# 448 columns of tables and norm weights made on chip instead of loaded

## The chip, the cores and the metric

One Trainium2 chip, all eight NeuronCores, one launch. Each core has TensorE (matrix products), VectorE, ScalarE, GpSimd (POOL in the profile) and SyncE (SP), which issues nearly all DMAs. The metric is the device time of the slowest core in microseconds; every core runs the same program on its own inputs, and the cores don't exchange data while it runs.

## The reference

One decoder layer over 256 positions of width 2048, in float32. All matrices are dense.

```
u   = rms_norm(h, norm1_w)
mq, mk, mv, mo, mi, mf, aq, ak, av = split(u @ w_in)      # 6152 columns
mq, mk = silu(causal conv of width 4)                      # mLSTM group, 4 heads
hm  = rms_norm(mlstm(mq, mk, mv, cap(mi), cap(mf))) * sigmoid(mo)
qa  = rope(rms_norm(aq, q_norm_w));  ka = rope(rms_norm(ak, k_norm_w))   # 8 heads of 128
ha  = rms_norm(sum over 3 dilated windows of attention(qa, ka, av))
h   = h + concat(hm, ha) @ w_out
out = h + (silu(u2 @ w_gate) * (u2 @ w_up)) @ w_down,  u2 = rms_norm(h, norm2_w)   # 5632 wide
```

`rope` turns each head by cosines and sines of position times frequency, 64 of each for a position; `q_norm_w` and `k_norm_w` have 128 values each and are the same for all heads and positions.

## The kernel before

A core has one of four groups of 64 own positions (T) and one of two halves of the output columns. It computes keys over all 256 positions (S), in two tiles of 128 (NJ), of which the last 64 rows are its own, and everything else for its own 64.

**The stream.** All weights reach a core as pieces of 128 rows x 8192 bytes, 1 MiB each, in the order of use. SyncE issues them one after the other, each into one of 23 slots of the on-chip memory (`piece_at`, lines 466 to 505); before each issue it waits until the last user of the slot is done with it. A piece holds two chunks of two tiles of 128 x 512; a step `s` of every engine's program stands for one chunk. Blocks come in this order (PLAN): MK (steps 0 to 7), MQ (8 to 15), two blocks MO (16 to 31), AK, two AQ, AK, then the values, the output projection and the feed-forward.

**The small inputs.** Between the first pieces SyncE issues x in parts, then `par` (line 509, behind the third piece) and `con` (line 511, behind the fourth). `con` has 128 rows of 1120 float32 columns that depend only on shapes: the identity (`ident`), triangular masks, attention masks, two stacked 64 x 64 identities (`stack2`), and cosines and sines for the keys' two tiles (K_COSK, K_SINK) and, stacked twice, for the own 64 positions (K_COSQ, K_SINQ). `par` has 464 columns: norm weights, convolution weights, the gates' columns of w_in, and q_norm_w and k_norm_w, each repeated on all 128 rows. Both raise `fixed_landed` to 32 together.

**Where the tables are used.** VectorE multiplies cosines and sines by the norm weights into `rope_k` and `rope_q` (`rope_table`, lines 1208 to 1217, at step AK_END[0] - 2 = 38). `stack2` is the right-hand side of `turned_sums` (line 932): TensorE adds the two halves of a block's result and turns it, in the output projection; VectorE scales it once (at R2_AT + 1) for the feed-forward. `own_of` is the right half of `ident` and picks the own 64 rows of the second tile.

**Order of work.** Each engine has a program written out by hand, a loop over `s` in which stages stand at fixed steps; engines meet through semaphores. TensorE's stages of a step (`mixer_stages`) stand ahead of its chunk (`in_chunk`). A float32 operand of MK and AK is split into a high and a low part: ScalarE copies the high part (line 562), VectorE subtracts (line 1190), three steps ahead of TensorE (lines 774 to 776). The MO blocks run at line 858, the gates at line 961 (step 8), their rows at lines 974 and 975, feed-forward chunks at line 793. On ScalarE, lines 672 to 685 are the convolution's first tap and SiLU, 652 and 656 the gates' exponential and logarithm, 589 the sigmoid, 659 the gate rows' copy. On VectorE, line 1243 scales the gates' weights at step IN_CH - 2 = 6, and 1223 is the taps.

Of the kernel before, what the change touches and what calls it, by code (L numbers as in the profile page):

```python
# [8 lines left out]
ALU = mybir.AluOpType  # L9
# [3 lines left out]
P = 128  # L13
# [145 lines left out]
K_ID, K_LOW, K_UP = _take(P), _take(P), _take(NJ * T)  # L159
K_ABS, K_S2, K_CAP, K_KEEP, K_GATE = _take(S), _take(T), _take(NJ * 8), _take(NJ * MH), _take(8)  # L160
K_COSK, K_SINK, K_COSQ, K_SINQ = _take(NJ * 64), _take(NJ * 64), _take(64), _take(64)
K_ALL = _n[0]


C_N2, C_AN, C_MN, C_CW, C_CB, C_GB, C_QW, C_KW, C_WG = 0, 16, 24, 32, 64, 72, 80, 208, 336
C_ALL = C_WG + KD * 8


def constants(group):


    c = np.zeros((P, K_ALL), np.float32)
    r = np.arange(P)
    own = group * T + np.arange(T)
    c[:, K_ID:K_ID + P] = np.eye(P)
    c[:, K_LOW:K_LOW + P] = r[:, None] > r[None, :]
    s_all = (np.arange(S) + T * (group + 1) - S)[:, None]
    d = own[None, :] - s_all
    causal = (d >= 0) & (s_all >= 0)
    seen = (causal & (d <= 128)) * 1 + (causal & (d % 4 == 0)) * 1 + (causal & (d % 16 == 0)) * 1  # L180

    def by_tile(a):
        return a.reshape(NJ, P, a.shape[1]).transpose(1, 0, 2).reshape(P, NJ * a.shape[1])

    c[:, K_UP:K_UP + NJ * T] = by_tile(causal)


    c[:, K_ABS:K_ABS + S] = np.tile(np.where(seen.T > 0, np.log(np.maximum(seen.T, 1.0)) * AD ** 0.5, NEG), (2, 1))
    c[:, K_S2:K_S2 + T] = np.tile(np.eye(T), (2, 1))
    c[:, K_GATE:K_GATE + 8] = (r[:, None] % 32) == np.arange(8)[None, :]  # L190
    c[:, K_CAP:K_CAP + NJ * 8] = by_tile(GATE_CAP * (s_all >= 0) * np.ones((1, 8)))
    c[:, K_KEEP:K_KEEP + NJ * MH] = by_tile(-1.0 * (s_all >= 0) * np.ones((1, MH)))
    inv = (np.float32(10000.0) ** (-np.arange(0, AD, 2, dtype=np.float32) / np.float32(AD))).astype(np.float32)
    ang = (np.arange(S, dtype=np.float32)[:, None] * inv[None, :]).astype(np.float64)
    ang_all = ang[np.maximum(s_all[:, 0], 0)]
    for j in range(NJ):
        c[:, K_COSK + 64 * j:K_COSK + 64 * j + 64] = np.cos(ang_all[j * P:(j + 1) * P])
        c[:, K_SINK + 64 * j:K_SINK + 64 * j + 64] = np.sin(ang_all[j * P:(j + 1) * P])
    c[:, K_COSQ:K_COSQ + 64] = np.tile(np.cos(ang[own]), (2, 1))
    c[:, K_SINQ:K_SINQ + 64] = np.tile(np.sin(ang[own]), (2, 1))  # L200
    return c
# [7 lines left out]

def build(nc, xw, norm1, params, consts, weights, out):  # L210
    with ExitStack() as ctx:
# [23 lines left out]
        par = sb("par", [P, C_ALL])  # L235
        n1 = sb("n1", [P, KD])
        raw_own = sb("raw_own", [P, PIECE * COLS])
        area_a = sb("area_a", [P, A_SLOTS * PIECE * COLS])
# [74 lines left out]
        x_own = h_t[:, :, :, :].rearrange("p n k t -> p (n k) t")  # L313
        odd_sum = own_sb[0:T, :, :].rearrange("p n c -> p (n c)")
        total = mix[:, :, :].rearrange("p t c -> p (t c)")[0:T, 0:OWN_COLS]
        h_sq = hm[:, :, :].rearrange("p n d -> p (n d)")[:, 0:8 * T].rearrange("p (n k t) -> p n k t", n=2, k=4)
# [10 lines left out]
        lower = con[:, K_LOW:K_LOW + P]  # L327
        stack2 = con[:, K_S2:K_S2 + T]

# [26 lines left out]
        tile_hi, tile_lo, last_landed = sem("tile_hi"), sem("tile_lo"), sem("last_landed")  # L356
        n1_landed, fixed_landed, own_kept = sem("n1_landed"), sem("fixed_landed"), sem("own_kept")
        hi_ready, lo_ready, chunk_used = sem("hi_ready"), sem("lo_ready"), sem("chunk_used")
        padded, ident_ready = sem("padded"), sem("ident_ready")
# [51 lines left out]
        GATES_AT = MK_END  # L411
        Z_AT = SPREAD_AT + 1

        LOGF_AT = Z_AT + 10
# [137 lines left out]
        def _(act):  # L552
# [62 lines left out]
            def out_block(n):  # L615
# [4 lines left out]
                act.activation(own_sb[:, n % 2, :], bank[OUT_BANK[n]][:, :], ACT.Copy).then_inc(out_copied, 1)  # L620

            act.wait_ge(padded, 1)
            act.activation(unread, one, ACT.Copy)
# [5 lines left out]
            for s in range(FFN0):  # L629
# [14 lines left out]
                if s == SPREAD_AT + 1:  # L644
                    act.wait_ge(r_spread, 1)
                    act.activation(r_row[:, :], bank[6][:, 0:S + 1], ACT.Copy).then_inc(r_copied, 1)
                if s == Z_AT + 1:
                    act.wait_ge(g_z, 2)
                    act.activation(z, z, ACT.Tanh, scale=1.0 / GATE_CAP).then_inc(g_tanh, 1)
# [121 lines left out]
        def _(pe):  # L771
# [164 lines left out]
            def mixer_stages(s):  # L936
# [7 lines left out]
                if s == SPREAD_AT:  # L944
# [7 lines left out]
                    mm.then_inc(r_spread, 1)  # L952

                if s == GATES_AT:


                    pe.wait_ge(wg_ready, 1)
                    for q in range(KD // 4):
                        for i in range(4):
                            kt = 4 * q + i  # L960
                            mm = pe.matmul(bank[7][32 * i:32 * i + 32, 0:S], wg[:, 8 * kt:8 * kt + 32], x_in[:, kt, 0:S],
                                           start=q == 0, stop=q == KD // 4 - 1)
                    mm.then_inc(g_projected, 1)
# [161 lines left out]
            def output_stages(s):  # L1125
                for n in range(NB):
                    if s == OUT_END[n] + 1:

                        pe.wait_ge(out_copied, n + 1)

                        pe.wait_ge(*((a_out, 1) if n < 2 else (h_ready, n - 1)))
                        turned_sums(bank[6 + n % 2], own_sb[:, n % 2, :], stack2).then_inc(h_turned, 1)
# [42 lines left out]
        def _(dve):  # L1175
# [32 lines left out]
            def rope_table(dst, w0, cos, sin, tiles):  # L1208

                for k, (c, base) in enumerate(((0, cos), (64, sin), (64, cos), (0, sin))):  # L1210
                    w = par[:, w0 + c:w0 + c + 64]
                    if tiles > 1:
                        mm = dve.tensor_tensor(dst[:, k, :, :], con[:, base:base + 64 * tiles].rearrange("p (j d) -> p j d", j=tiles),
                                               w.unsqueeze(1).broadcast_to([P, tiles, 64]), ALU.mult)
                    else:
                        mm = dve.tensor_tensor(dst[:, k, :], con[:, base:base + 64], w, ALU.mult)
                settle(mm)
# [12 lines left out]
            def mixer_stages(s):  # L1230
# [9 lines left out]
                if s == IN_CH - 2:  # L1240
                    dve.wait_ge(fixed_landed, 32)
                    dve.wait_ge(padded, 3)
                    dve.tensor_tensor(wg_scaled, wg_raw, n1[:, :].unsqueeze(2).broadcast_to([P, KD, 8]), ALU.mult).then_inc(wg_ready, 1)

# [113 lines left out]
                if s == AK_END[0] - 2:  # L1358

                    dve.wait_ge(chunk_used, A_EARLY[1])  # L1360
                    rope_table(rope_k, C_KW, K_COSK, K_SINK, NJ)
                    rope_table(rope_q, C_QW, K_COSQ, K_SINQ, 1)
                for n in range(2):
# [99 lines left out]
            for s in range(FFN0, CHUNKS):  # L1463
# [5 lines left out]
                if s == R2_AT + 1:  # L1469
                    dve.wait_ge(h_root, 1)  # L1470
                    dve.tensor_scalar(sum_r2[:, :], stack2, r2, None, ALU.mult).then_inc(r2_ready, 1)
                for g in range(GROUPS):
# [105 lines left out]
```

## Time and profile before

| | us |
|---|---|
| median of three runs | 567.57 (566.86 to 568.58) |
| the profiled execution | 567.21 |
| its span, slowest core | 565.2 (cores 560.2 to 565.2) |
| TensorE busy | 459.0 (81%) |
| VectorE, ScalarE, GpSimd busy | 113.2, 102.1, 27.3 |
| moved by DMA | 186.09 MB, 329 GB/s over the span |

The page cuts the span into 40 slices of 14.1 us; a digit is a busy share in tenths. "Us to landing" counts from a DMA's issue to its last count, with all that was queued ahead of it. A core's DMAs run on 16 rings side by side; each of them carries 8 of a transfer's 128 rows, one packet a row, and one count at the end (packets under 512 B). The chain of waits is followed back from the last instruction; its shares were DMA 54%, TensorE 41%, VectorE 2%, ScalarE 1%. In a timeline, brackets give the engine's idle time before an instruction and what ended it.

### The profile page before, as it was taken

To read this page: it belongs to the slowest core of one execution; us is meant where nothing else is said; L and a number is where in the kernel's file an instruction comes from. 1 tells how busy PE (TensorE), PEld (TensorE's weight loads), DVE (VectorE), ACT (ScalarE), POOL (GpSimd) and SP (SyncE) were. 2 spreads that over 40 slices of the span, in tenths; PEclk is the share of its full clock that TensorE was granted. 3 is DMA by queue.
4 is the path that set the end of the run, shared out by engine and by line. 5 is a ranking of instruction groups with operands and counts; after the bars stand their busy time and mean duration, and the time that the engine had idled before them with its cause. 6 is when DMAs were issued, how large, how long until landed. Compare 5 with 4: busy or idle time off the path is not lost.

```text
span 565.2 us, 7141 instructions; the slowest of 8 cores (560.2 to 565.2 us)
## 1 busy us (share of the span) xinstructions
PE 459.0 (81%) x3082; PEld 252.7 (45%) x3082; DVE 113.2 (20%) x230; ACT 102.1 (18%) x188; POOL 27.3 (5%) x34
## 2 busy tenths in 40 slices
PE   4899899999999999999988676666666766657666
PEld 4899577877877857344322221212221222212122
DVE  3744553666343000120000000000000000000001
ACT  4741642443332212001000000000000000000000
POOL 0460000100100000120000000000000000000000
PEclk9999999999999999999998989999999899999999
DMA  7999999999999999999999999999999999999992
GB/s 211 337 344 337 322 343 347 344 336 342 337 334 343 350 331 345 333 343 330 339 348 343 327 346 339 342 346 340 337 337 341 339 340 331 339 348 346 335 306 93
DMA packets 27694, 186.09 MB, mean 329 GB/s; under 512 B 3216, under 2 KB 3856, under 8 KB 5648
## 3 DMA queue, kind: packets, MB, share of 16 engines
q1 hardware_dynamic: 27584, 185.58, 97.0%
q8 instruction: 24, 0.39, 0.3%
q10 hardware_dynamic: 80, 0.07, 0.0%
q14 instruction: 6, 0.05, 0.0%
HBM read 185.37 MB, written 0.26 MB: 328 GB/s over the span
## 4 chain that ended last, share of the span: by engine, by line
DMA 54%; PE 41%; DVE 2%; ACT 1%; SPq 1%; issue 0%; POOL 0%; DVEq 0%
DMA raw_late<-weights 24%; PE bank L793 13%; DMA raw_own<-weights 11%; PE bank L774 6%; DMA raw_b<-weights 6%; PE bank L775 6%; PE bank L776 6%; DMA raw_x<-weights 6%; DMA area_a<-weights 5%; PE bank L818 3%; PE bank L808 3%; DMA raw<-weights 2%; PE bank L1064 1%; PE bank L932 1%; DVE w_lo L1190 0%
## 5 line engine op out<-in xcount | busy, mean ns | idle before, releaser
L793 PE MATMUL bank<-raw_late,area_c 128*64 128x512 f32 x280 | 70.9, 626 | 29.3 <-DMA raw_late<-weights 29.3
L1478 DVE COPY area_e<-bank 128x512 f32<-128x512 f32 x11 | 7.6, 692 | 269.6 <-PE bank L793 269.6
L793 PE MATMUL bank<-raw_x,area_c 128*64 128x512 f32 x200 | 48.3, 600 | 14.8 <-DMA raw_x<-weights 14.7
L793 PEld LDWEIGHTS bank<-raw_late,area_c 128*64 128x64 f32 x280 | 19.3, 141 | 74.4 <-issue 43.8
L756 ACT ACTIVATE area_e<-bank 128x512 f32<-128x512 f32 x11 | 6.6, 597 | 252.1 <-PE bank L793 252.1
L793 PE MATMUL bank<-raw,area_c 128*64 128x512 f32 x160 | 38.4, 600 | 16.4 <-DMA raw<-weights 16.4
L793 PE MATMUL bank<-raw_b,area_c 128*64 128x512 f32 x120 | 29.4, 601 | 13.6 <-DMA raw_b<-weights 13.6
L793 PEld LDWEIGHTS bank<-raw_x,area_c 128*64 128x64 f32 x200 | 13.1, 137 | 43.7 <-issue 21.5
L793 PEld LDWEIGHTS bank<-raw,area_c 128*64 128x64 f32 x160 | 10.5, 137 | 41.5 <-issue 21.7
L793 PE MATMUL bank<-area_a,area_c 128*64 128x512 f32 x80 | 21.0, 646 | 9.2 <-DMA area_a<-weights 9.2
L774 PE MATMUL bank<-w_hi,u_store 128*128 128x512 f32 x64 | 26.1, 408 | 2.0 <-DVE w_lo L1190 2.0
L774 PE MATMUL bank<-u_store,w_hi 128*128 128x256 f32 x64 | 19.5, 305 | 9.7 <-DVE w_lo L1202 7.9
L776 PE MATMUL bank<-w_hi,u_store 128*128 128x512 f32 x64 | 25.1, 392 | 0.0
L775 PE MATMUL bank<-w_lo,u_store 128*128 128x512 f32 x64 | 25.0, 390 | 0.0
L793 PEld LDWEIGHTS bank<-raw_b,area_c 128*64 128x64 f32 x120 | 8.0, 136 | 31.4 <-issue 18.6
L1190 DVE TENSOR_TENSOR w_lo<-raw_x,w_hi 128x1024 fp32r<-128x1024 f32 x14 | 17.1, 1224 | 20.5 <-ACT w_hi L562 20.5
L932 PEld LDWEIGHTS bank<-sum_r,area_e 128*64 128x64 f32 x352 | 14.8, 138 | 11.5 <-issue 9.4
L775 PE MATMUL bank<-u_store,w_hi 128*128 128x256 f32 x64 | 19.2, 300 | 0.0
L562 ACT ACTIVATE w_hi<-raw_x 128x1024 fp32r<-128x1024 f32 x14 | 14.7, 1058 | 24.6 <-PE bank L776 19.4
L776 PE MATMUL bank<-u_store,w_lo 128*128 128x256 f32 x64 | 19.2, 299 | 0.0
L774 PEld LDWEIGHTS bank<-u_store,w_hi 128*128 128x128 f32 x64 | 13.4, 210 | 9.8 <-DVE u_store L1197 7.8
L536 POOL TENSOR_TENSOR seen<-seen 128x256 f32<-128x256 f32 x15 | 15.8, 1056 | 22.2 <-ACT seen L580 20.4
(242 smaller groups left out, 621.3 us busy)
## 6 DMA issues: line engine op xcount, KB each, us to landing
raw_x<-weights SPq DMA_DIRECT2D x45, 1024.0 KB, 32.8
raw<-weights SPq DMA_DIRECT2D x39, 1024.0 KB, 32.4
raw_late<-weights SPq DMA_DIRECT2D x39, 1024.0 KB, 33.4
raw_b<-weights SPq DMA_DIRECT2D x27, 1024.0 KB, 32.2
area_a<-weights SPq DMA_DIRECT2D x14, 1024.0 KB, 32.6
raw_own<-weights SPq DMA_DIRECT2D x7, 1024.0 KB, 33.1
raw_x<-xw SPq DMA_DIRECT2D x7, 256.0 KB, 10.9
area_c<-weights SPq DMA_DIRECT2D x1, 1024.0 KB, 22.7
```

The source lines that it names most:

```text
L536: pool.tensor_tensor(sum_sq, sum_sq, x_sq[:, kt % 3, :], ALU.add).then_inc(x_added, 1)
L562: act.activation(w_hi[:, i % DEPTH, :, :], chunk_at(c), ACT.Copy).then_inc(hi_ready, 1)
L756: act.activation(gate_sb, bank[ffn_bank(g, 0)][:, :], ACT.Copy).then_inc(gate_copied, 1)
L774: pe.matmul(ps, s_hi, m_hi, start=start, stop=False, skip_group_check=skip)
L775: pe.matmul(ps, s_hi, m_lo, start=False, stop=False, skip_group_check=skip)
L776: return pe.matmul(ps, s_lo, m_hi, start=False, stop=stop, skip_group_check=skip)
L793: mm = pe.matmul(ps[T * k:T * k + T, :], tile(k), w[:, k, :], start=start and T * k >= added, stop=stop, skip_group_check=added > 0)
L808: mm = pe.matmul(bank[MV_BANK][T * i:T * i + T, MV * k:MV * k + MV], seen_m[:, kt % SEEN, head:head + T], w[:, k, MV * i:MV * i + MV], sta ...
L818: mm = pe.matmul(bank[AV_BANK][T * i:T * i + T, AD * n:AD * n + AD], seen_a[:, kt % 2, T * head:T * head + T], w[:, n // 2, AD * (head % 4 ...
L932: mm = pe.matmul(ps[T * i:T * i + T, T * k:T * k + T], source[:, P * k + T * i:P * k + T * i + T], scale, start=True, stop=True)
L1190: dve.tensor_tensor(w_lo[:, i % DEPTH, :, :], chunk_at(c), w_hi[:, i % DEPTH, :, :].bitcast(F32), ALU.subtract).then_inc(lo_ready, 1)
L1478: dve.tensor_copy(up_sb, bank[ffn_bank(g, 1)][:, :]).then_inc(up_copied, 1)
```

## The change

Four tables no longer come from memory. `con` loses `stack2` and the own cosines and sines (192 columns), `par` loses the two spread norm weights (256 columns). In their place:

- a new input `head_norms` of 1 row x 256 columns (k_norm_w, q_norm_w). ScalarE issues its DMA as its first instruction, into a row of `mix` that is not yet in use;
- at step ROW_AT = MQ_END + 2 = 18 TensorE spreads that row over 128 partitions, as a product with a row of ones, into bank 4, and picks the own rows of the second tile's cosines and sines out of `con` by `own_of`, twice, side by side (four products of 64 columns); ScalarE copies the 384 columns to `rope_w` at step 19;
- VectorE adds the two halves of the identity into `stack2` at step 6, ahead of line 1243's work;
- `rope_table` reads `rope_w`, and waits once for it; TensorE waits for `stack_ready` ahead of each of the four turned sums of the output projection, VectorE once ahead of `sum_r2`.

The on-chip memory keeps its size: `rope_w` (384) and `stack2` (64) take the 448 columns.

```diff
-K_ABS, K_S2, K_CAP, K_KEEP, K_GATE = _take(S), _take(T), _take(NJ * 8), _take(NJ * MH), _take(8)
-K_COSK, K_SINK, K_COSQ, K_SINQ = _take(NJ * 64), _take(NJ * 64), _take(64), _take(64)
+K_ABS, K_CAP, K_KEEP, K_GATE = _take(S), _take(NJ * 8), _take(NJ * MH), _take(8)
+K_COSK, K_SINK = _take(NJ * 64), _take(NJ * 64)
...
-C_N2, C_AN, C_MN, C_CW, C_CB, C_GB, C_QW, C_KW, C_WG = 0, 16, 24, 32, 64, 72, 80, 208, 336
+C_N2, C_AN, C_MN, C_CW, C_CB, C_GB, C_WG = 0, 16, 24, 32, 64, 72, 80
+R_KW, R_QW, R_COSQ, R_SINQ, R_ALL = 0, 128, 256, 320, 384
...
+        norm_row = mix[0:1, :, :].rearrange("p t c -> p (t c)")[:, 512:512 + 2 * AD]
...
+            act.dma_start(norm_row[:, :], head_norms).then_inc(row_landed, 16)
             act.wait_ge(padded, 1)
...
+                if s == ROW_AT + 1:
+                    act.wait_ge(row_spread, 1)
+                    act.activation(rope_w[:, :], bank[4][:, 0:R_ALL], ACT.Copy).then_inc(rope_w_ready, 1)
...
+                if s == ROW_AT:
+                    pe.wait_ge(row_landed, 16)
+                    pe.wait_ge(padded, 1)
+                    pe.wait_ge(fixed_landed, 32)
+                    pe.matmul(bank[4][:, R_KW:R_KW + 2 * AD], one[0:1, :].broadcast_to([1, P]), norm_row[:, :], start=True, stop=True)
+                    for table, base in ((R_COSQ, K_COSK), (R_SINQ, K_SINK)):
+                        for i in range(2):
+                            mm = pe.matmul(bank[4][T * i:T * i + T, table:table + 64], own_of, con[:, base + 64:base + 128],
+                                           start=True, stop=True)
+                    mm.then_inc(row_spread, 1)
...
                         pe.wait_ge(out_copied, n + 1)
+                        pe.wait_ge(stack_ready, 1)
...
-                    w = par[:, w0 + c:w0 + c + 64]
+                    w = rope_w[:, w0 + c:w0 + c + 64]
...
-                        mm = dve.tensor_tensor(dst[:, k, :], con[:, base:base + 64], w, ALU.mult)
+                        mm = dve.tensor_tensor(dst[:, k, :], rope_w[:, base:base + 64], w, ALU.mult)
...
+                    dve.tensor_tensor(stack2, ident[:, 0:T], ident[:, T:P], ALU.add).then_inc(stack_ready, 1)
                     dve.tensor_tensor(wg_scaled, wg_raw, n1[:, :].unsqueeze(2).broadcast_to([P, KD, 8]), ALU.mult).then_inc(wg_ready, 1)
...
                     dve.wait_ge(chunk_used, A_EARLY[1])
-                    rope_table(rope_k, C_KW, K_COSK, K_SINK, NJ)
-                    rope_table(rope_q, C_QW, K_COSQ, K_SINQ, 1)
+                    dve.wait_ge(rope_w_ready, 1)
+                    rope_table(rope_k, R_KW, K_COSK, K_SINK, NJ)
+                    rope_table(rope_q, R_QW, R_COSQ, R_SINQ, 1)
...
                     dve.wait_ge(h_root, 1)
+                    dve.wait_ge(stack_ready, 1)
...
-                                 spread(igate_b), spread(fgate_b), spread(q_norm_w), spread(k_norm_w),
+                                 spread(igate_b), spread(fgate_b),
...
+            "head_norms": np.concatenate([k_norm_w.reshape(1, -1), q_norm_w.reshape(1, -1)], axis=1),
```

## Rows read from the trace of the kernel before

**Rows 1.** the profile page, parts 2, 3 and 6: 40 slices, main queue, issues

```profile
DMA  7999999999999999999999999999999999999992
GB/s 211 337 344 337 322 343 347 344 336 342 337 334 343 350 331 345 333 343 330 339 348 343 327 346 339 342 346 340 337 337 341 339 340 331 339 348 346 335 306 93
...
q1 hardware_dynamic: 27584, 185.58, 97.0%
...
raw_late<-weights SPq DMA_DIRECT2D x39, 1024.0 KB, 33.4
```

**Rows 2.** busy time by stage, core 7 (columns in the first row)

```profile
core 7: us, PE busy (x) PEld busy (x) DVE busy (x) ACT busy (x) POOL busy (x), PEclk, DMA share, GB/s
...
141.00:170.00 29.00, 29.00 (x220) 22.87 (x218) 10.87 (x22) 9.95 (x23) 1.63 (x1) 1.00 1.00 336
460.00:520.00 60.00, 38.39 (x202) 11.68 (x200) 1.36 (x3) 1.96 (x4) 0.00 (x0) 1.00 0.99 338
540.00:555.00 15.00, 10.14 (x72) 3.53 (x68) 1.12 (x2) 0.38 (x1) 0.00 (x0) 1.00 0.83 285
```

**Rows 3.** line 505, the piece issued at 148.5 us

```profile
L505 SPq DMA_DIRECT2D raw_late<-weights x1: 328/328/328, 148.5 to 148.5; - x1
...
DMA to landing us min/median/max: 11.2/11.2/11.2
```

**Rows 4.** span and mean granted clock, two of the eight cores

```profile
core 0: 561.0 us, clock 0.997
...
core 7: 565.2 us, clock 1.000
```

**Rows 5.** DMA of 18 to 20.5 us: packets, main queue

```profile
DMA packets 409, 0.78 MB, mean 314 GB/s; under 512 B 50, under 2 KB 178, under 8 KB 397
...
q1 hardware_dynamic: 409, 0.78, 98.3%
```

**Rows 6.** DMA of 200 to 220 us: packets, main queue

```profile
DMA packets 922, 6.73 MB, mean 337 GB/s; under 512 B 101, under 2 KB 101, under 8 KB 101
...
q1 hardware_dynamic: 921, 6.72, 99.3%
```

**Rows 7.** timeline of the end: the DMA issued by ScalarE

```profile
562.62 0.55 ACTq L768 DMA_DIRECT2D out<-mix  x1
```

**Rows 8.** timeline of the start: ScalarE's first work on x

```profile
4.36 0.51 ACT L569 ACTIVATE u_store<-raw_x,n 128x256 fp32r<-128x256 f32 x1 [2.13 <-DMA raw_x<-xw]
```

**Rows 9.** groups by form, TensorE, 30 to 70 us

```profile
L961 PE MATMUL bank<-raw_x,wg 128*32 128x256 f32 x32 | 1.9, 382 | 0.0
```

**Rows 10.** chain of waits: start us, us, what

```profile
240.08 0.47 PE bank L932 x16
```

**Rows 11.** tile con: ns min/median/max, starts, forms

```profile
L932 PE MATMUL bank<-con,own_sb x64: 219/222/270, 235.5 to 249.1; 128*64 128x64 f32 x64
...
L1216 DVE TENSOR_TENSOR area_a<-con,par x4: 216/218/226, 90.6 to 91.1; 128x64 f32<-128x64 f32 x4
```

**Rows 12.** timeline of TensorE, 54 to 75 us (idle time before, and its end)

```profile
62.73 0.27 PE L974 MATMUL bank<-con,small 128*4 128x128 f32 x1 [1.06 <-DVE area_e L1297]
...
71.80 0.47 PE L774 MATMUL bank<-w_hi,u_store 128*128 128x512 f32 x1 [2.94 <-DVE w_lo L1190]
```

**Rows 13.** groups by form, ScalarE

```profile
L604 ACT ACTIVATE area_e<-bank 128x512 f32<-128x512 f32 x1 | 0.6, 597 | 1.3 <-PE bank L818 1.3
```

**Rows 14.** timeline of ScalarE, 46 to 72 us

```profile
56.84 1.43 ACT L678 ACTIVATE raw_own<-raw_own,par 128x64 f32<-128x64 f32 x4
...
69.34 2.00 ACT L562 ACTIVATE w_hi<-raw_x 128x1024 fp32r<-128x1024 f32 x2 [4.61 <-DMA raw_x<-weights]
```

**Rows 15.** timeline of VectorE, 46 to 72 us

```profile
61.50 0.17 DVE L1294 TENSOR_TENSOR small<-small 128x8 f32<-128x8 f32 x1
```

**Rows 16.** timeline of all engines, 33 to 35.5 us

```profile
33.25 0.82 DVE L1243 TENSOR_TENSOR wg<-par,n 128x128 f32<-128x128 f32 x1
...
34.77 1.07 PE L961 MATMUL bank<-raw_x,wg 128*32 128x256 f32 x16
```

More of the change, by code:

```diff
@@ L188, in constants @@
     c[:, K_ABS:K_ABS + S] = np.tile(np.where(seen.T > 0, np.log(np.maximum(seen.T, 1.0)) * AD ** 0.5, NEG), (2, 1))
-    c[:, K_S2:K_S2 + T] = np.tile(np.eye(T), (2, 1))
     c[:, K_GATE:K_GATE + 8] = (r[:, None] % 32) == np.arange(8)[None, :]
@@ L198, in constants @@
         c[:, K_SINK + 64 * j:K_SINK + 64 * j + 64] = np.sin(ang_all[j * P:(j + 1) * P])
-    c[:, K_COSQ:K_COSQ + 64] = np.tile(np.cos(ang[own]), (2, 1))
-    c[:, K_SINQ:K_SINQ + 64] = np.tile(np.sin(ang[own]), (2, 1))
     return c
@@ L207, in mix_place, with build @@
     return 4 * (head // 2) + 2 * k + head % 2
-def build(nc, xw, norm1, params, consts, weights, out):
+def build(nc, xw, norm1, head_norms, params, consts, weights, out):
     with ExitStack() as ctx:
@@ L236, in build @@
         n1 = sb("n1", [P, KD])
+        rope_w = sb("rope_w", [P, R_ALL])
+        stack2 = sb("stack2", [P, T])[:, :]
         raw_own = sb("raw_own", [P, PIECE * COLS])
@@ L327, in build @@
         lower = con[:, K_LOW:K_LOW + P]
-        stack2 = con[:, K_S2:K_S2 + T]
         up_to = con[:, K_UP:K_UP + NJ * T].rearrange("p (j t) -> p j t", j=NJ)
@@ L357, in build @@
         n1_landed, fixed_landed, own_kept = sem("n1_landed"), sem("fixed_landed"), sem("own_kept")
+        row_landed, row_spread, rope_w_ready, stack_ready = sem("row_landed"), sem("row_spread"), sem("rope_w_ready"), sem("stack_ready")
         hi_ready, lo_ready, chunk_used = sem("hi_ready"), sem("lo_ready"), sem("chunk_used")
@@ L412, in build @@
         Z_AT = SPREAD_AT + 1
+        ROW_AT = MQ_END + 2
         LOGF_AT = Z_AT + 10
```

## The prediction

> **What bounds the kernel now.** I read the 40 slices first. The DMA row is at 9 in every slice but the first and the last, and the rate stays at 322 to 350 GB/s from the second slice to the thirty-eighth, whatever the engines do [rows 1]. Then the table by stage: the DMA share is 1.00 where TensorE is never idle (141 to 170 us, PE 29.00 of 29.00) and 0.99 where TensorE idles a third of the time (460 to 520 us, PE 38.39 of 60) [rows 2]. So one resource is full throughout, the 16 rings that bring in the 185 MB, and the engines work in its shadow; in the second half TensorE plainly waits for pieces.
>
> Two readings must hold for that to be the bound. First, the queue must never run dry. A piece of 1 MiB takes 1.0486 MB / 338 GB/s = 3.1 us of all rings, and the usual piece lands 32 to 33 us after its issue (medians), so about ten pieces are under way [rows 1]. The thinnest place is at 148.5 us, where SyncE had waited long for a slot: the piece issued there lands after 11.2 us [rows 3]. Less its own 3.1 us that leaves 8.1 us of older work on the ring that finishes last. Second, the end must hang on the last landing. It does: between 540 and 555 us the share falls to 0.83 [rows 2], which means that some rings have run out and the slowest one still works. The metric is the slowest core: core 7 needs 565.2 us and core 0 561.0 us for the same program and the same bytes [rows 4]. The profiled execution took 567.21 us, 2.0 us more than the span of its slowest core, and lies 0.36 us under the median of the three runs, 567.57. I work out a difference, and take it from either.
>
> **The change, part by part.** *Bytes that go.* con loses 192 columns (64 of the double identity, 64 own cosines, 64 own sines), par loses 256 (two norm weights spread over 128 partitions): 448 columns x 4 B x 128 rows = 229,376 B. Both are still one DMA of 128 rows, so each of 16 rings carries 8 rows of each as before, shorter ones: par 1856 to 832 B, con 4480 to 3712 B. What does a byte cost in a row? In 18 to 20.5 us, 409 packets kept the rings busy 98.3% of the time: 50 are under 512 B (counts, nearly free), 128 are the rows of par (1856 B), 219 are 2048 B and 12 are 8192 B [rows 5]. In 200 to 220 us, 921 packets of the queue filled 99.3%, 101 of them counts and the rest 8192 B [rows 6]. The second window gives 16 x 20 us x 0.993 / 820 = 387 ns for a row of 8192 B. The first gives (16 x 2.5 us x 0.983 - 12 x 0.387) / 347 = 100 ns for a row of 1977 B on average. The slope is (387 - 100) / (8192 - 1977) = 46 ns per 1000 B, with some 9 ns per row that stay. So a ring saves 8 x (1024 + 768) B x 0.046 ns = **0.66 us**, an estimate from these rows. The ends: nothing, if a row costs the same whatever its length; and 229,376 B at the 314 GB/s of the first window, 0.73 us, if nothing of a row's price is fixed. I take 0.66: between rows of 8192 and of 1977 B the price goes almost by length.
>
> These bytes stand in the queue ahead of the fourth and the fifth piece, on rings that are full from the second slice on [rows 1], so every later landing comes 0.66 us earlier, the last one too. The work behind the last landing is not touched.
>
> *A DMA that comes.* One row of 1 KB goes out on ScalarE's queue, ahead of the table load that opens its program. An issue on that queue takes 0.55 us [rows 7]. ScalarE has 2.13 us of idle time before its first real work at 4.36 us, which waits for the first tile of x [rows 8], so the issue costs nothing; without that cover it would cost 0.55. Its one row costs a ring at most what a row of 1977 B costs, 0.1 us, and at least nothing; I take 0.05, which is inside the rounding of the sum. It is needed at some 55 us.
>
> Here a rule of the Trainium skill speaks against the change: "DMA: Bandwidth & Descriptors", section "Anatomy of one DMA", puts a fixed price of about 2 us on any DMA, with bytes at 436 GB/s on top, so a transfer of 1 KB is nearly all overhead and cutting 229 KB out of two that remain saves 0.53 us by its rate. By its rate the sum would end at 567.57 - 0.53 + 0.05 = 567.1 us, and the 2 us would count if something waited for the new transfer. The trace shows no pause of that kind between queued transfers (rings 98.3% and 99.3% full [rows 5, 6]), and nothing waits for the new one for 50 us.
>
> *TensorE.* At step 18 (third chunk of the first output-gate block, near 55 us) it gets one product of 1 x 128 by 256 columns and four of 128 x 64 by 64 columns. Both tables have long landed by then, since line 1243 at 33.25 us waits for them [rows 16]. A float32 product is two instructions here: line 961 has 32 for its 16 products. Four of those stand side by side in the array and 32 take 1.9 us [rows 9], so one of 256 columns holds its part of the array for 4 x 1.9 / 32 = 0.24 us, and the wide product costs 0.48. The 64-column ones pass at 0.47 us for 16 instructions, as the turned sums do [rows 10], so eight cost 0.24. I take 0.7 us; below it could be half of that, if the two passes overlap; the upper end has each instruction end before the next, 2 x 0.382 + 8 x 0.222 = 2.5 us [rows 9, 11]. The cover: TensorE idles 1.06 us before line 974, waiting for VectorE, and 2.94 us before 71.80, where the first AK chunk's piece has landed at 69.34 us and is split by ScalarE and then VectorE [rows 12, 14]. That is 4.0 us against 2.5, or 3.3 once the piece comes 0.66 earlier. So at 71 us TensorE is again at the pace of the landing, and the work behind it starts earlier by the same 0.66 us. Without the cover it would add 0.7 to a stretch with 8.1 us of queue in hand, still nothing at the end.
>
> *ScalarE.* One copy of 128 x 384 out of PSUM: at most the 597 ns of 128 x 512 [rows 13], and at least nothing; I take 0.5, as three quarters of the columns plus something fixed. It stands behind line 678 and ahead of the logarithm's table load, in a run that is full from 56.84 us to 64.73; behind that run lie 4.61 us idle up to the split of the AK piece [rows 14]. Queued behind its wait are the logarithm, both SiLUs, the sigmoid and the copy of the gate rows. VectorE needs the logarithm at line 1294, which it reaches at 61.50 us straight from other work, with no idle time before it [rows 15], so TensorE's wait at 62.73 doesn't grow. Cost nothing; uncovered 0.5.
>
> *VectorE.* The sum of two identities, 128 x 64: 218 ns as at line 1216 [rows 11]. It goes ahead of line 1243, which ends at 34.07 us; TensorE takes the gates up at 34.77 [rows 16]. 0.70 us of cover, 0.22 used; uncovered it would hold back one slot by 0.22 us. The rotary tables keep their eight operations, and their new wait is met 30 us before. The four waits for the double identity on TensorE and the one on VectorE are met 200 us before; what such a wait costs no row shows: from nothing to 0.22 us each like the shortest product (1.1 us for five), at 230 to 262 us, with some ten pieces under way. Nothing.
>
> **Sum:** -0.66 + 0.05 + 0 = about -0.6 us. By the profiled execution 567.21 - 0.6 = 566.6; by the median 567.57 - 0.6 = **567.0 us**. That is 0.1%.
>
> **Rivals.** (1) *The rows cost by number, not by length.* The 128 + 128 rows remain, so nothing is saved: 567.6 us. For it: a ring's pace between 40 and 550 us may be set by something else than its bytes. Against it: 100 against 387 ns in the two windows. (2) *The slowest pair drifts further (the slower side).* Smaller inputs and one more of them may move where the weights lie in HBM. Cores 0 and 7 differ by 4.2 us on equal bytes [rows 4], so something outside the program slows the rings of one pair by 0.7%. If the slow cores lose that once more, 567.0 + 4.2 = 571.2 us; it decides from 2.3 us of added lag on (0.4% of the stream), place: the whole stream, seen as a lower rate from 40 to 540 us. Against it: nothing in the change touches the stream, and cores 6 and 7 agree, which looks like the place of the pair more than of the data. (3) *The same with the other sign*: the lag goes, and the time falls to core 0's: 567.0 - 4.2 = 562.8. (4) *The queue runs dry at 148.5 us*: TensorE 2.5 + ScalarE 0.6 + VectorE 0.2, all uncovered, with landings 0.66 earlier, take 4.0 of the 8.1 us. Only twice that, 8.1, would stall the last ring, and it is slower by 0.3% (569.3 us) from 10.4 us on, 2.3 more.
>
> **How the numbers follow.** My forecast 0.72, (1) 0.12, (2) 0.07, (3) 0.07, (4) 0.02. The three runs of before lie within 1.72 us, so a median can be off by half a us to either side; the forecast's own range is 566.1 to 567.9. With (1) and the near parts of (2) and (3) I give 565.7 to 568.3. What can be told from no change is 0.3%, 1.7 us: faster means below 565.87, slower above 569.27. Faster: (3) and 0.04 for scatter, 0.11. Slower: (2) and (4), less the part of (2) under 2.3 us, 0.08. Same: 0.81.
>
> **What would show it.** Right: 185.35 MB in place of 185.58 on the main queue and 97% of the span as now; con landing about 0.7 us earlier; the first AK split at 68.7 us in place of 69.34; TensorE idle before AK some 1.5 to 2.5 us; 141 to 170 us still at a share of 1.00; the last landing 0.5 to 0.8 us earlier. Wrong: a DMA share under 0.97 near 150 us (4); a mean rate more than 0.4% off at a full share (2 or 3); con no earlier (1).

## The result and the profile after

The changed kernel took **569.45 us** (568.29 to 571.15 in 12 runs) against 568.00 us (566.67 to 569.42) before, in runs that took turns: a ratio of **1.0025**, 95% interval [1.0013, 1.0037]. It is 1.45 us slower, where 0.6 us faster was forecast, and lies 1.15 us above the top of the range. The profiled execution took 570.22 us. Executions in which the cores of one die ran at a lower clock, some per cent longer, are left out of all ratios.

The page's parts 2 and 3 of the changed kernel, as [rows 1]:

```profile
DMA  7999999999999999999999999999999999999991
GB/s 219 329 339 331 337 329 331 336 344 338 342 337 328 341 334 347 344 339 329 337 339 347 342 328 332 345 342 344 339 342 331 340 343 339 339 338 341 336 313 55
...
q1 hardware_dynamic: 27584, 185.35, 96.6%
```

The bytes went as worked out: 185.35 MB in place of 185.58, in the same 27,584 packets. The shorter rows cost less, too: in the two traces a row of par took 91.2 ns before and 52.9 after, a row of con 208.0 and 170.2 (means of all cores). That is 8 x (38.3 + 37.8) ns = 0.61 us less on each ring. The rings are as full as before and still the span is longer. Span and granted clock of the cores, as [rows 4]:

```profile
core 0: 564.5 us, clock 0.996
core 1: 566.7 us, clock 0.988
core 2: 562.2 us, clock 0.994
core 3: 565.5 us, clock 0.996
core 4: 568.1 us, clock 1.000
core 5: 567.1 us, clock 0.997
core 6: 563.0 us, clock 0.997
core 7: 566.7 us, clock 0.996
```

Core 6, one of the two slowest of the profiled execution before, is now among the fastest, and core 4 is last. Over the 12 runs the cores' mean spans all lie between 563.6 and 564.8 us. So which core is slow changes from one execution to the next; these runs show no pair that is always slow.

Now the new work, one piece at a time, on core 7, the core of the rows before. First TensorE (timeline, 54 to 75 us), as [rows 12]:

```profile
54.85 0.69 PE L966 MATMUL bank<-mix,small 1*128 1x256 f32 x2
55.47 0.45 PE L969 MATMUL bank<-con 128*64 128x64 f32 x8
...
71.04 0.47 PE L782 MATMUL bank<-w_hi,u_store 128*128 128x512 f32 x1 [2.00 <-DVE w_lo L1210]
```

From 54.85 to 55.92 the new products take at most 1.07 us, with the tails of one group over the next. The wait of 1.06 us for VectorE before the gate rows is gone, filled as expected, and 2.00 us are left of the 2.94 before AK. ScalarE, 52 to 72 us, as [rows 14]:

```profile
57.01 1.44 ACT L686 ACTIVATE raw_own<-raw_own,par 128x64 f32<-128x64 f32 x4
58.36 0.47 ACT L654 ACTIVATE rope_w<-bank 128x384 f32<-128x384 f32 x1
...
68.58 2.00 ACT L566 ACTIVATE w_hi<-raw_x 128x1024 fp32r<-128x1024 f32 x2 [3.29 <-DMA raw_x<-weights]
```

The copy takes 0.47 us and 3.29 us of idle time remain behind it. The last line gives the time at which the first AK piece is there: 68.58 us in place of 69.34, 0.76 us earlier on this core. It is not so on every core. On core 1 the same split begins later, in the kernel before at

```profile
68.08 2.00 ACT L562 ACTIVATE w_hi<-raw_x 128x1024 fp32r<-128x1024 f32 x2 [3.19 <-DMA raw_x<-weights]
```

and in the changed kernel at

```profile
69.17 2.00 ACT L566 ACTIVATE w_hi<-raw_x 128x1024 fp32r<-128x1024 f32 x2 [3.82 <-DMA raw_x<-weights]
```

Cores 1, 3 and 5 are later and the mean of all eight cores is 0.21 us earlier (68.50 to 68.29). The landing of con itself came at 27.7 us in place of 27.8 (mean of eight cores), where 0.7 us earlier was to be the sign. The start of ScalarE's program (core 4, all engines):

```profile
0.74 0.51 ACTq L626 DMA_DIRECT2D mix<-head_norms  x1
1.29 1.28 ACT L628 ACT_TABLE_LOAD   x1 [1.29 <-PEq L1594]
...
3.46 0.51 ACT L573 ACTIVATE u_store<-raw_x,n 128x256 fp32r<-128x256 f32 x1 [0.67 <-DMA raw_x<-xw]
```

The issue of 0.51 us pushes the table load back, and 0.67 us of idle time are left before x (2.40 us on core 7, where x came at 5.15 us). VectorE and TensorE at the gates (core 7, 31.5 to 36 us), as [rows 16]:

```profile
33.41 0.76 DVE L1263 TENSOR_TENSOR stack<-con 128x64 f32<-128x64 f32 x1
34.09 0.28 DVE L1264 TENSOR_TENSOR wg<-par,n 128x128 f32<-128x128 f32 x1
...
34.92 1.29 PE L980 MATMUL bank<-raw_x,wg 128*32 128x256 f32 x20
```

Line 1264 ends at 34.37 us, before TensorE comes for it. Then the thin place (busy time by stage, core 7), as [rows 2]:

```profile
141.00:170.00 29.00, 29.00 (x219) 22.56 (x219) 11.36 (x24) 10.30 (x26) 1.63 (x1) 1.00 0.99 337
460.00:520.00 60.00, 38.67 (x216) 12.24 (x216) 1.96 (x4) 1.97 (x4) 0.00 (x0) 1.00 1.00 341
```

The share is 0.99, and the pieces issued at 147.7 and 148.1 us land after at least 11.9 us (line 509, core 7), as [rows 3]:

```profile
L509 SPq DMA_DIRECT2D raw_late<-weights x2: 328/434/539, 147.7 to 148.1; - x2
...
DMA to landing us min/median/max: 11.9/13.5/15.2
```

The queue did not run dry there. So none of the waits shown has grown, the rings carry fewer bytes, and at the end the kernel is behind.

### The profile page after: what moved, and what is told of

It is laid out like the page before. It is cut to its first block, busy times and chain, and to the rows that moved or that the text cites. A ratio compares the mean times of both kernels' runs of the same rounds, so it can differ in the third digit from the quotient of the medians.

```text
span 568.1 us, 7167 instructions; the slowest of 8 cores (562.2 to 568.1 us)
## 1 busy us (share of the span) xinstructions
PE 456.3 (80%) x3092; PEld 251.7 (44%) x3092; DVE 113.2 (20%) x231; ACT 102.7 (18%) x189; POOL 27.2 (5%) x34
## 3 DMA queue, kind: packets, MB, share of 16 engines
q1 hardware_dynamic: 27584, 185.35, 96.6%
## 4 chain that ended last, share of the span: by engine, by line
DMA 60%; PE 35%; DVE 2%; ACT 1%; SPq 1%; issue 0%; POOL 0%; DVEq 0%
DMA raw_late<-weights 18%; DMA raw_b<-weights 12%; DMA raw_own<-weights 12%; DMA raw_x<-weights 11%; PE bank L801 8%; PE bank L782 6%; PE bank L783 6%; PE bank L784 6%; DMA area_a<-weights 5%; PE bank L826 3%; PE bank L816 3%; DMA raw<-weights 2%; PE bank L1083 1%; DVE w_lo L1210 0%; PE bank L940 0%
## 5 line engine op out<-in xcount | busy, mean ns | idle before, releaser
L801 PE MATMUL bank<-raw_late,area_c 128*64 128x512 f32 x280 | 67.8, 601 | 30.6 <-DMA raw_late<-weights 30.6
L801 PE MATMUL bank<-area_a,area_c 128*64 128x512 f32 x80 | 19.3, 601 | 9.2 <-DMA area_a<-weights 9.2
```

The lines of the kernel that those rows point to most:

```text
L801: mm = pe.matmul(ps[T * k:T * k + T, :], tile(k), w[:, k, :], start=start and T * k >= added, stop=stop, skip_group_check=added > 0)
```

## The experiments

Each ratio below is to the kernel before, run in turns with it on the same chip. The runs stand in five groups (the first four; the 8 KB row to the weights first; the three sums and the old sizes once more; no gaps and one array cut at a time; one array padded), on four chips, so values of one group compare best.

The theories, as they came up: **A**, the new inputs move the weights in HBM and the stream is slower throughout (rival 2 of the prediction); **B**, ScalarE's early DMA disturbs the rings for good; **C**, the difference belongs to the occasion; **D**, the new engine work delays slots. Later **A1** (the odd 1 KB of the new input), **A2** (the place of the weights by the sum of what lies ahead of them), **A3** (the shape of the two cut transfers) and **A2'** (the sizes of the arrays themselves).

**The changed kernel again.** 

> The changed kernel once more, beside the runs of this call. Theory A (the inputs lie elsewhere in HBM and the whole stream runs at a lower pace), theory B (ScalarE's DMA at the start disturbs the rings for good) and theory D (the new engine work delays slots) all expect about 1.0025 of the kernel before, between 1.0013 and 1.0037. Theory C (nothing real beyond the saved bytes; the first difference belongs to the occasion) expects 0.999.

Measured 569.44 us, 1.0025 [1.0011, 1.0039]. C falls.

**Inputs at their old sizes.**

```diff
-sp.dma_start(par[:, :], params)
+sp.dma_start(par[:, :], params[:, 0:C_ALL])               # params: 464 columns wide
-sp.dma_start(con[:, :], consts)
+sp.dma_start(con[:, :], consts[:, 0:K_ALL])               # consts: 1120 columns wide
-act.dma_start(norm_row[:, :], head_norms)
+act.dma_start(norm_row[:, :], params[0:1, C_ALL:C_ALL + 2 * AD])
```

> The changed kernel, but its inputs keep their sizes of before in memory: con and par are read as the first 928 and 208 columns of arrays of 1120 and 464 columns, and the row of norm weights comes out of par's array, so there is no new input. The same bytes move as in the changed kernel. A: the stream gets its old pace, the saved bytes show, 0.999 (about 567.4 where before has 568.0), and a mean packet of 8192 B of 384.3 ns as before against 385.6 in the changed kernel. B and D: no better than the changed kernel, 1.0025. C: 0.999, and the changed kernel beside it 0.999 too.

Measured 567.53 us, **0.9989** [0.9963, 1.0015]. The same bytes, the same work on every engine and ScalarE's DMA included: B and D fall, since both want 1.0025. The second expectation, on the mean packet, failed: in its one profile a packet of 8192 B took 385.0 ns on average (60 to 520 us, all cores), between the changed kernel's 385.7 and the 384.3 of before. Those two were profiled apart from this group; in it the changed kernel has 385.3, and so has the kernel before with ScalarE's DMA, the next run below.

**The kernel before with ScalarE's DMA.**

```diff
+act.dma_start(norm_row[:, :], params[0:1, C_QW:C_QW + 2 * AD]).then_inc(row_landed, 16)
 act.wait_ge(padded, 1)
```

> The kernel before plus one DMA of 1 KB issued by ScalarE as its first instruction, out of par's array into a row not in use; nothing else changed. B: 1.003 or more, since the bytes are not saved here (the 0.25% and the 0.1% that the change saves). A, C and D: 1.000, within 0.001.

Measured 0.9995 [0.9980, 1.0010]: B falls again.

**The kernel before with the cut inputs.**

```diff
-sp.dma_start(par[:, :], params)
+sp.dma_start(norm_row[:, :], head_norms)
+sp.dma_start(par[:, 0:C_KEPT], params)                    # 208 columns wide
+sp.dma_start(par[:, C_KEPT:C_ALL], extra[:, 0:256])       # an input of its own, behind weights
-sp.dma_start(con[:, :], consts)
+sp.dma_start(con[:, 0:K_KEPT], consts)                    # 928 columns wide
+sp.dma_start(con[:, K_KEPT:K_ALL], extra[:, 256:448])
```

> The kernel before, with all its bytes and its engine work, but with the inputs cut as in the changed kernel: con and par from arrays of 928 and 208 columns, the other 448 columns from an array that comes last among the inputs, and the 1 KB row as an input of its own; three more DMAs on SyncE's queue in the first 12 us. A: 1.003 to 1.004 (the lower pace and none of the saved bytes). B, C and D: 1.000 to 1.001 (at most 0.5 us for three more issues at the start).

Measured **1.0027** [1.0008, 1.0046]. The loss comes with the inputs, without any of the change's work on the engines. The three more DMAs explain little of it: the first AK split stands at 69.83 us against 69.58 in the run above it (mean of all cores), 0.25 us later, where the whole loss is 1.5 us. That leaves the question of what in the inputs.

**The row's input padded to 8 KB.**

```diff
-"head_norms": [k_norm_w, q_norm_w]                        # 1 x 256
+"head_norms": [k_norm_w, q_norm_w, zeros(1792)]           # 1 x 2048, 256 of them read
```

> The changed kernel, but the new input is an array of 1 x 2048 columns (8 KB) of which the first 256 are read; con and par keep their cut sizes. The same bytes move. Theory A1 (what hurts is the 1 KB input ahead of the weights: all other inputs are whole multiples of 8192 B, so that with inputs laid one behind the other the rows of 8192 B of every piece start 1024 B off a multiple of 8192): 0.999 of the kernel before. Theory A2 (the new sizes of con and par move the weights to a worse place, whatever the 1 KB does): 1.0025, as the changed kernel.

Measured 1.0033 [1.0018, 1.0047]: not the odd 1 KB, A1 falls.

**The kernel before with a 1 KB input, and with one of 4 KB.** ScalarE's DMA as in the run before, out of an input of its own between norm1 and params.

> The kernel before with its old con and par, plus an input of 1 KB of its own between norm1 and params, which ScalarE loads at the start into a row not in use (the run before with that DMA out of par's array was at 0.9995). A1: 1.003, the lower pace without the saved bytes. A2: 1.000.

> As the kernel before with the 1 KB input, but that array has 1024 columns (4 KB), of which 256 are read. A1 in its strict form (a row of 8192 B must start on a multiple of 8192): 1.003. A1 in a weaker form (what counts is a smaller unit, up to 4096 B, that the 1 KB breaks): 1.000. A2: 1.000.

Measured 1.0011 [0.9997, 1.0026] and 1.0001 [0.9987, 1.0016]. A small new input as such costs nothing that these runs can tell.

**The weights first.**

```diff
-def build(nc, xw, norm1, head_norms, params, consts, weights, out):
+def build(nc, weights, xw, norm1, params, consts, head_norms, out):
```

> The changed kernel with its inputs in another order: the weights first and the 1 KB row last. A1: 0.999, since nothing small lies ahead of the weights. A2: a third place, so anything between 0.998 and 1.004; 0.999 only by chance. If inputs are not laid one behind the other in their order, the order doesn't matter and it stays at 1.0025.

Measured 1.0016 [1.0001, 1.0030]: the order doesn't bring back what was lost.

**The row's input padded until the sum ahead of the weights is the old one; the kernel before with a sum that matches the cut one; and the sum at 4 MiB.**

```diff
-"head_norms": [k_norm_w, q_norm_w]
+"head_norms": [k_norm_w, q_norm_w, zeros(57344 - 256)]    # the changed kernel: 229,376 B
+"head_norms": [k_norm_w, q_norm_w, zeros(991232 - 256)]   # the kernel before: 3,964,928 B
+"head_norms": [k_norm_w, q_norm_w, zeros(376832 - 256)]   # the changed kernel: 1,507,328 B
```

> The changed kernel with con and par cut, their arrays cut too, but the new input padded to 1 x 57344 columns (229,376 B, just what con and par lose), of which 256 are read. If inputs lie one behind the other in their order, the weights lie where they lay before. Theory A2 (the place of the weights): 0.999 of the kernel before. Theory A3 (the shape of the two cut transfers, shorter rows read from a narrower array, upsets the rings from the start on): 1.003, as the changed kernel with the 8 KB row.

> The kernel before with con and par whole, plus the row DMA by ScalarE from an input of 3,964,928 B (4 MiB less 229,376 B) ahead of the weights; 1 KB of it is read. A2, if what counts is the place within 4 MiB or a smaller power of two: 1.003 to 1.004, since the weights then stand where the cut inputs put them, with no byte saved. A2 otherwise, and A3: 1.000.

> The changed kernel with the new input padded to 376,832 columns, so that the inputs ahead of the weights sum to 4 MiB exactly. A2: a third place, between 0.998 and 1.004; below 0.9985 it would be a place better than the one of before. A3: 1.003.

Measured 1.0017 [1.0006, 1.0029], 0.9996 [0.9980, 1.0012] and 1.0026 [1.0009, 1.0043]. A2 falls twice: the changed kernel stays slow with the old sum, and the kernel before stays where it was with 4 MB more ahead of the weights. The third value lies where A2 allowed any. What falls is the sum of what lies ahead in the order of the inputs; that the inputs lie in this order was a premise, and no trace shows it.

**The old sizes once more.** 

> The run with the inputs at their sizes of before once more (par and con read as parts of the wide arrays, the row out of par's array), for a second and independent value. A2 and A3: 0.999, from 0.9975 to 1.0005; with the first value of 0.9989 the saved 0.6 us would then stand on two.

Measured **0.9987** [0.9973, 1.0001]. The two values agree.

**Old sizes, rows without gaps.** The wide arrays differ from the cut ones in two ways: their size, and gaps between the rows that are read.

```diff
-sp.dma_start(con[:, :], consts[:, 0:K_ALL])               # rows 4480 B apart
+sp.dma_start(con[:, :], consts[:, 0:P * K_ALL].rearrange("a (p c) -> (a p) c", c=K_ALL))   # 3712 B apart
```

and so for par. 

> The changed kernel with con's and par's arrays at their old sizes and no new input, as in the two runs at 0.9989 and 0.9987, but the cut rows now lie one behind the other from the array's start (3712 and 832 B apart in place of 4480 and 1856), and the 1 KB row behind par's rows. Theory A3 (rows of 3712 and 832 B read without gaps are what upsets the rings): 1.0025. Theory A2' (the sizes of the arrays decide, by where the memory they are taken from puts things): 0.999.

Measured 0.9996 [0.9983, 1.0008]: the gaps don't do it, A3 falls. What is left of the differences is the sizes.

**One array cut at a time.** 

> The changed kernel with only con's array cut to 928 columns; par is read out of the wide array of 464 columns, which also holds the row. If the loss hangs on con's array (by A3 or A2'): 1.0025. If on par's: 0.999. If on both in parts: near 1.001.

> The changed kernel with only par's array cut to 208 columns; con is read out of the wide array of 1120 columns, the row is an input of 4 KB. If the loss hangs on par's array (by A3 or A2'): 1.0025. If on con's: 0.999. In parts: near 1.001.

Measured 1.0012 [1.0000, 1.0023] with con's array cut and 0.9995 [0.9981, 1.0008] with par's. The first is near the value that was expected if both arrays count in parts, the second is not. Taken beside each other, the runs with con's array cut are 0.8 us (standard error 0.4) longer than those of the two kernels of this group with con's array whole. So it hangs on con's array in part at the least. Whether par's array brings the rest of the 1.0025, or this chip takes the change more lightly, these runs can't say: the kernel with both arrays cut was not among them.

**One array padded.** The changed kernel with an unread tail behind con's rows, which are read 3712 B apart as they were:

```diff
-"shape_consts": constants(group)                          # 475,136 B
+"shape_consts": [constants(group), zeros(24576)]          # flat, 573,440 B (98,304 B unread)
+"shape_consts": [constants(group), zeros(11264)]          # flat, 520,192 B
+"shape_consts": [constants(group), zeros(13312)]          # flat, 528,384 B
```

> The changed kernel with one difference: con's array has 98,304 B behind its rows that are never read, so it has its old size of 573,440 B. If the size of that one array decides: 0.9993, as with all sizes kept and rows without gaps (0.9996) or with par's array alone cut (0.9995). If par's size or the new input count as much: 1.0012 to 1.0025.

> The same with con's array at 520,192 B, 4 KB under 512 KiB. If the size decides by a step at 512 KiB: 1.0025. If any step lies elsewhere, or the loss grows with the cut: a value between 0.999 and 1.0025, about 1.001 by its place between the two sizes.

> The same with con's array at 528,384 B, 4 KB over 512 KiB. By a step at 512 KiB: 0.9993. Otherwise as the run before, about 1.001.

Measured 0.9996 [0.9981, 1.0011], 1.0010 [0.9995, 1.0025] and **0.9992** [0.9977, 1.0006]. With the first and the third tail no loss is seen. The kernel without a tail was not run beside them; beside each other, the runs with the middle tail are 0.7 us (standard error 0.3) longer than those with the other two. The middle value is the one expected without a step at 512 KiB, the third the one expected with it, and their intervals overlap: the step is not shown.

Put together, with the ratio to the kernel before:

```
the change, con's array of 528,384 or 573,440 B:  0.9989 0.9987 0.9996 0.9995 0.9996 0.9992               mean 0.9993
the change, con's array of 475,136 or 520,192 B:  1.0025 1.0025 1.0033 1.0016 1.0017 1.0026 1.0012 1.0010  mean 1.0020
bytes and work of before, con's array 573,440 B:  0.9995 1.0011 1.0001 0.9996                             mean 1.0001
bytes and work of before, con's array 475,136 B:  1.0027
```

Par's array is cut, too, in the last three of the first row, and in all but the 1.0012 of the second. The two rows of the change don't meet. The difference of their means is 0.0028, 1.6 us, and the row above has 0.0007, 0.4 us, to the good. In the last two groups of runs, where con's array was cut or padded by itself, it is 0.8 and 0.7 us between kernels that ran beside each other, half of that. So that the sizes of the inputs' arrays cost the 1.6 us is shown, and not how it is shared between con's and par's.

**Where the 1.6 us sit.** Each transfer is counted by its 16 rings one by one, so the traces give when the middle ring and when the last one had it. The lag of the last behind the middle one, in us, in one profiled execution of each kernel (mean of the eight cores, transfers by order of landing; last column: the core with the most lag; standard errors of the means over kernels behind +-):

```
con's array                    25th transfer  101st         141st         last whole piece  its worst core
528,384 B and more (11)        1.34 +- 0.04   3.07 +- 0.16  3.94 +- 0.23  4.16 +- 0.28      6.21 +- 0.35
520,192 B and less (9)         1.35 +- 0.09   3.29 +- 0.26  4.66 +- 0.40  5.14 +- 0.36      7.65 +- 0.54
```

At 49 us they are alike; the gap opens along the stream, and the worst core's lag, on which the metric mostly hangs (it is the slowest core in 14 of the 20), is 1.4 us longer at the last whole piece. At the very last transfer, half a piece, it is 1.2 us (5.36 +- 0.40 against 6.58 +- 0.63). That is near the size of the loss, but it rests on one execution of each kernel and is about twice its standard error (0.64 and 0.75), with single kernels out of line (the kernel before with ScalarE's DMA has a mean lag of 6.2 us at the last whole piece).

The last ring is not all of it. The mean time of a packet of 8192 B, in ns (60 to 520 us, all cores, mean over the kernels of a group of runs):

```
group of runs                                  con's array small   large
before and after                               385.66              384.29
changed again to cut inputs                    385.43              385.17
8 KB row to weights first                      384.43              383.86
three sums, old sizes once more                385.76              385.02
no gaps, one array cut at a time               384.41              383.97
one array padded                               384.45              384.18
```

In every group the packets take longer with the small array, by 0.6 ns on average (standard error 0.2). A ring carries 174 x 8 = 1392 such rows of weights, so 0.8 us, half of the loss, lies in a slightly slower pace of the rings on average.

The saved bytes show early on even where the kernel as a whole lost 0.33%, though only as a mean over the cores. First the row of ScalarE's first AK split on core 0 (timeline, 60 to 73 us) in the changed kernel with the row's input padded to 8 KB:

```profile
68.16 2.00 ACT L566 ACTIVATE w_hi<-raw_x 128x1024 fp32r<-128x1024 f32 x2 [2.96 <-DMA raw_x<-weights]
```

And the same row of core 0 in the kernel before with the input of 4 KB, on the same chip:

```profile
69.12 2.00 ACT L564 ACTIVATE w_hi<-raw_x 128x1024 fp32r<-128x1024 f32 x2 [4.19 <-DMA raw_x<-weights]
```

Core 0 is 0.96 us earlier and core 4 is 0.51 us later (69.34 against 68.83). Over all cores the two kernels of this group with cut bytes stand at 67.89 and 67.78 us, the two with the bytes of before both at 68.48: 0.65 us earlier, and later at the end.

The Trainium skill says of loads in one clause ("DMA: Bandwidth & Descriptors", section "iDMA fabric — 4 AXI ports for 8 engines, asymmetric across TPBs") that a bulk load runs at the pace of its slowest engine. The trace agrees: the middle ring has the last whole piece 4 to 5 us before the piece is complete.

**What stays open.** Why the size of an array that is read once, in the first 28 us, changes the pace of the rings, and how far the last one falls behind, in the following 500 us. No trace shows where an array lies. That inputs are placed by their size, and that the 182 MB of weights get another place by it, fits all ratios, but no run here separates it from another effect of the size.

## Why the prediction was wrong

*The bytes (-0.66 us).* Right in mechanism and size: 0.61 us of packet time less on each ring, and the first AK split 0.65 us earlier, as a mean over eight cores, among the four kernels of one group. So rival 1, that a row costs the same whatever its length, falls. Of the signs that were named for it, con landed 0.1 us earlier, not 0.7, and the AK split came at 68.58 us on core 7 as forecast (68.7), which is luck in part: the mean over the cores moved by 0.21 us, and the cores of one execution lie between 67.67 and 69.17 us. With con's array at 528,384 B or more the whole kernel keeps 0.4 us. The price that the prediction takes from the Trainium skill ("DMA: Bandwidth & Descriptors", section "Anatomy of one DMA") is stated there for DMAs issued from GpSimd, and SyncE and ScalarE issue those here; by its rate the bytes are worth 0.53 us.

*The new DMA (0.05, issue hidden).* The issue took 0.51 us against 0.55, and 0.67 us of cover were left on core 4. The run of the kernel before with that DMA was at 0.9995.

*TensorE (0.7, hidden), ScalarE (0.5, hidden), VectorE (0.22, hidden).* Measured at most 1.07, 0.47, and line 1264 ending 0.30 later than line 1243 did (34.37 against 34.07). TensorE took up to half as much again as its price: the wide product runs 0.62 us before the narrow ones begin, against 0.48. VectorE's new line 1263 took 0.76 us against 0.22, but line 1264 behind it took 0.28 where line 1243 took 0.82. All hidden where the prediction put the cover; 2.00 us of it remained against the forecast 1.5 to 2.5.

*Rivals 3 and 4 (the lag goes; the queue runs dry).* Neither happened: the time rose, and there were 11.9 us to landing at the thin place, with a share of 0.99 where 1.00 was named.

*The step that failed* is the one that the sum took for granted: that the other 185 MB cost what they cost before. The prediction had it as rival 2, at 0.07, "Against it: nothing in the change touches the stream, and cores 6 and 7 agree, which looks like the place of the pair more than of the data". Both halves were wrong. The sizes of the inputs are part of the change, and they touch the stream: with its inputs cut and nothing else saved the kernel before went to 1.0027. And the two cores' agreement was read off one execution; over twelve of the changed kernel the cores are alike. The term was also mis-sized: 4.2 us, the difference of two cores in one execution, against 1.6 us measured. A loss of that size gives 567.0 + 1.6 = 568.6 us, outside a range whose top came from the scatter of three runs, with a rival of 4.2 us too far off to pull it up. Another 0.43 us lies in the base: the kernel before has a median of 568.00 over twelve runs, not 567.57. Its place, a lower mean rate, was half right, but the sign that was named for it, more than 0.4%, was too coarse: a packet took 0.6 of 384 ns longer, 0.16%, on average over the groups of runs. The other half is the last ring's lag, as far as one execution of each kernel can tell.

## What to carry to other kernels

When a kernel is bound by one long stream of DMA, count the bytes that a change saves, and check the mean time of a packet and the last ring too: the busy share can stay while every packet takes a little longer and the slowest of 16 rings, which sets the end, falls further behind. A change of the inputs' sizes is a change to such a kernel, even of arrays that are read once at the start; before a small gain is credited or a loss is explained by the code, run the new code on inputs of the old sizes (here an unread tail on one array came near it), and the old code on inputs of the new ones. Run what is to be compared side by side, and read a difference of cores over several executions and a difference of kernels over all cores, not from one.

## What was not expected of the hardware

The changed kernel with an unread tail of 53,248 B behind an input of 475,136 B stands at 0.9992, without it at 1.0025: 0.33%, 1.9 us, three times the 0.61 us measured for the 229 KB that are no longer loaded. The two values are of different occasions; beside each other, tails of 53,248 and 45,056 B differ by 0.18%, with intervals that overlap. And the core that ends last changes: six different ones in the twelve executions of the changed kernel, whose cores' spans go from 560.7 to 569.1 us, with the same program and the same bytes on every core.
